# Rotary halves by way of DRAM: stores and shifted loads in place of products with a permutation matrix

## The chip, the cores and the metric

The program runs on 1 core of one Trainium2 chip. The metric is the device time of one execution, in microseconds (us); smaller is better. All arithmetic is float32, by way of pairs of float32r products where weights are involved.

## The reference, cut to what matters

Two layers of a hybrid backbone work on 128 context tokens and 512 latent tokens. Each layer projects the normalised input into the columns of four mixers: neighbourhood attention ("na"), windowed attention ("swa"), Fourier mixing, and differential attention ("df"). In "swa" and "df" the latent queries and keys are turned by an axial rotary embedding before the scores are formed:

```
def rope_1d(x, pos):
    ...
    x1, x2 = xf[..., :half], xf[..., half:]
    return jnp.concatenate([x1 * cos - x2 * sin, x2 * cos + x1 * sin], axis=-1).astype(x.dtype)

def axial_rope(x, rows, cols):
    h = x.shape[-1] // 2
    return jnp.concatenate([rope_1d(x[..., :h], rows), rope_1d(x[..., h:], cols)], axis=-1)
```

So each channel needs, beside itself, the channel half a group away. For "swa" heads of 64 channels the partners are 16 channels apart (blocks of 32), for "df" maps of 32 channels they are 8 apart (blocks of 16). The context tokens are not turned.

## The kernel before, in words

Activations lie transposed: channels on the 128 partitions, the 640 tokens along the free axis. `qk` holds 11 chunks of 128 channels. Every weight product is a chunk of 128 output channels: for each of 8 input chunks three float32r products (high and low parts of weight and input) over two halves of 320 tokens, `product` at L504. A weight unit comes from DRAM into `wst` (two slots), ScalarE copies its high part into `wr` (`weight_hi`, L851), VectorE subtracts to get the low part (`weight_lo`, L1118), and TensorE then uses it.

The order of every engine is written by hand, one function per engine, and semaphores join them. After the projection and the first Fourier step, the attention part of a layer runs over 30 pairs `p` of units (`PAIRS`): pairs 0 and 1 are the context tokens of "na", pairs 2 to 9 its latent tiles, then "swa" from 10, then "df" from 20. Between the small products of the pairs TensorE fills in 32 gate-and-branch jobs of 10 steps each (`fill`, 6 products of 128x320 a step). Pair 0 takes all of job 0, job 1 starts in pair 1 and job 2 in pair 3.

For each pair, TensorE issues: the transposes of the last pair's probabilities (`turn_probs`, L636), one step of fill, the values product of the last pair (`values`, L654), one step of fill, the scores of this pair (`scores`, L615 and L622), and the rest of the fill.

The rotation is done for seven chunks of `qk` (`TURNS`: two "swa" query chunks, the "swa" key chunk, four "df" chunks), one each in pairs 1 to 7. TensorE multiplies the chunk's 512 latent columns by a signed permutation from `con` (L760) into the PSUM tile `ss`. VectorE multiplies that by the sine (`rotate`, L1217) ahead of the pair's `outputs` and `maxima`, and behind them multiplies the chunk by the cosine and adds (`rotated`, L1222 and L1223). TensorE's scores of the pair wait until the PSUM tile has been read (`rot_read`), and the scores of pair 10 wait for all seven turns (`roped`).

ScalarE's order within a pair is: copies of the transposed probabilities to `pts` (L908), the tanh of a finished gate, then `jobs_hi` (the high part of the weights two jobs on, L851), then `exps` (the exponentials of this pair, L896). For pair 1, `jobs_hi` handles the weights of job 2, and stands ahead of the exponentials of pair 1. TensorE's first instruction of pair 2, the transposes of pair 1, waits for those exponentials (`s_exp`).

SyncE issues every transfer of the program on one queue, in program order: around the start of the attention part the rotary tables `rp` (L416), the five context key chunks `okT` (L420), the context values `ovt` (L422), and then in the loop over pairs the bias tiles (`pair_bias`, L382) and the weights two jobs ahead (`job_weight`, L368). The SyncE loop around the change reads:

```
for p in range(NP + 1):
    if p >= 2 and p + 1 < NP:
        pair_bias(l, p + 1)
    for n in starts_in(p):
        job_weight(l, n + 2)
        ahead = n + 3
```

Of the kernel before, what the change touches and what calls it, by code (L numbers as in the profile page):

```python
# [20 lines left out]
F32 = mybir.dt.float32  # L21
F32R = mybir.dt.float32r
ALU = mybir.AluOpType
ACT = mybir.ActivationFunctionType
AX = mybir.AxisListType

P = 128
DM = 1024
KD = DM // P
NCTX, NLAT = 128, 512  # L30
T = NCTX + NLAT
# [4 lines left out]
HD = 64  # L36
# [9 lines left out]
NA_Q, SWA_Q, DIFF_Q, NA_K, DIFF_K, SWA_K = 0, 2, 4, 6, 8, 10  # L46
# [38 lines left out]
NF = F_OF[NP]  # L85
# [80 lines left out]
def build(nc, xT, ada, adb, win, wgu, wo, wff, wfa, wfb, vec, cond, fgv, cst, rope, dft, bias, ckT, cvt,  # L166
          yT, okT, ovt):
    with ExitStack() as ctx:
        def sem(name):
            return ctx.enter_context(nc.semaphore(name))  # L170
# [58 lines left out]
        sel = st[:, 80:82]  # L229
        xs = nc.dram_tensor("xs", (P, KD, T), F32, kind="Internal").ap()  # L230

        lp = [ctx.enter_context(nc.psum_tensor(f"lp{i}", [P, 2, 512], F32)) for i in range(2)]
        ss = [ctx.enter_context(nc.psum_tensor(f"ss{i}", [P, 2, 512], F32)) for i in range(2)]
        sflat = [t[:, :, :].rearrange("p a b -> p (a b)") for t in ss]
# [36 lines left out]
        mods, mod_out = sem("mods"), sem("mod_out")  # L271
        turned, v_out = sem("turned"), sem("v_out")
        f1, f2, f3, f4, f_sin = [sem(n) for n in ("f1", "f2", "f3", "f4", "f_sin")]
        rot, rot_read, roped = sem("rot"), sem("rot_read"), sem("roped")
        s_ready, s_pre, s_exp, s_comb = sem("s_ready"), sem("s_pre"), sem("s_exp"), sem("s_comb")
        t_done, pt_out, pv_done, o_out = sem("t_done"), sem("pt_out"), sem("pv_done"), sem("o_out")
        sub_a, sub_s, sub_d = sem("sub_a"), sem("sub_s"), sem("sub_d")
# [63 lines left out]
        def rounds_next(l):  # L341
            return rounds_late(l) + 2 * AG_L

        TURNS = [(c, C_RS) for c in (SWA_Q, SWA_Q + 1, SWA_K)] + [(c, C_RD) for c in (DIFF_Q, DIFF_Q + 1, DIFF_K, DIFF_K + 1)]

        block = ctx.enter_context(nc.Block())

# [1 line left out]
        def _(sy):  # L349
# [47 lines left out]
            for l in range(L):  # L397
# [20 lines left out]
                    sy.wait_ge(drained[s], gate0(l))  # L418
                for n, c in enumerate((NA_K, NA_K + 1, DIFF_K, DIFF_K + 1, SWA_K)):
                    sy.dma_start(okT[l, :, n], qk[:, c, 0:NCTX]).then_inc(st_k, 16)  # L420
                sy.wait_ge(v_out, l * NV_TM + 5)
                sy.dma_start(ovt[l], V[:, 0, :]).then_inc(st_k, 16)  # L422

                ahead = 2
# [3 lines that stand above are left out]
                    for n in starts_in(p):  # L428
                        job_weight(l, n + 2)
                        ahead = n + 3  # L430

                sy.wait_ge(s_ready, 2 * NP * (l + 1))
                sy.wait_ge(st_k, 16 * 6 * (l + 1))
# [65 lines left out]
        def _(pe):  # L499
# [97 lines left out]
            def scores(l, p):  # L597

                kind, t, c = PAIRS[p]
                if p == 0:  # L600
                    pe.wait_ge(f4, 2 * l + 2)
                else:
                    pe.wait_ge(pt_out, l * NF + F_OF[p])
                if 1 <= p <= len(TURNS):
                    pe.wait_ge(rot_read, l * len(TURNS) + p)
                if p == TURN_NA - 1:
                    pe.wait_ge(roped, (l + 1) * len(TURNS))
                if p == 2:
                    pe.wait_ge(ld_ck, 16 * (l + 1))
                lo, n = span_of(kind, t)  # L610
                q0 = 0 if t is None else NCTX + t * P
                if n:
                    for u in range(2):
                        qc, kc, r, m, _ = unit(p, u)
                        pe.matmul(sflat[u][:, NLAT - n * P:NLAT], qk[r:r + m, qc, q0:q0 + P],  # L615
                                  qk[r:r + m, kc, NCTX + lo * P:NCTX + (lo + n) * P], start=True, stop=True)
                if p:

                    pe.wait_ge(o_out, l * NF + F_OF[p])
                for u in range(2):  # L620
                    qc, kc, r, m, cc = unit(p, u)
                    pe.matmul(sflat[u][:, NLAT:KEYS], qk[r:r + m, qc, q0:q0 + P],  # L622
                              qk[r:r + m, kc, 0:NCTX] if t is None else ck[r:r + m, cc, :], start=True, stop=True)\
                        .then_inc(s_ready, 1)
# [47 lines left out]
            for l in range(L):  # L672
# [79 lines left out]
                for p in range(NP + 1):  # L752
                    if p:
                        turn_probs(l, p - 1)
                    fill(l, p, "a")
                    if 1 <= p <= len(TURNS):

                        pe.wait_ge(pt_out, l * NF + F_OF[p - 1] + 1)
                        n = p - 1
                        pe.matmul(ss[0][:, 0, :], con[:, TURNS[n][1]:TURNS[n][1] + P], qk[:, TURNS[n][0], NCTX:T],  # L760
                                  start=True, stop=True).then_inc(rot, 1)
                    if p in (TURN_NA, TURN_SWA):
                        pe.wait_ge(pt_out, l * NF + F_OF[p])
                        turn_branch(l, p)
                        fill(l, p, "x")
                        pe.wait_ge(br_lo, l * PER_BR + (4 if p == TURN_NA else 6))
                    if p:
                        values(l, p - 1)
                    fill(l, p, "b")
                    if p < NP:  # L770
                        scores(l, p)
                    fill(l, p, "z")
# [310 lines left out]
        def _(ve):  # L1083
# [127 lines left out]
                        own.step(ve.tensor_reduce(mx, S[:, lo:KEYS], AX.X, ALU.max))  # L1211
                        ve.tensor_scalar(mx, mx, -(1.0 if kind == "na" else SC_DIFF), None, ALU.mult).then_inc(s_pre, 1)  # L1212

            def rotate(l, n):

                ve.wait_ge(rot, l * len(TURNS) + n + 1)
                ve.tensor_tensor(tmp[:, 0, 0:NLAT], ss[0][:, 0, :], rp[n >= 3][:, 1, :], ALU.mult).then_inc(rot_read, 1)  # L1217

            def rotated(l, n):
                c = TURNS[n][0]  # L1220
                ve.wait_ge(rot_read, l * len(TURNS) + n + 1)
                own.step(ve.tensor_tensor(tmp[:, 1, 0:NLAT], qk[:, c, NCTX:T], rp[n >= 3][:, 0, :], ALU.mult))  # L1222
                ve.tensor_tensor(qk[:, c, NCTX:T], tmp[:, 0, 0:NLAT], tmp[:, 1, 0:NLAT], ALU.add).then_inc(roped, 1)  # L1223
                ve.wait_ge(roped, l * len(TURNS) + n + 1)

            def sums(l, p):
# [51 lines left out]
            own.step(ve.memset(sqacc[:], 0.0))  # L1278
            ve.wait_ge(ld_c, 16)
            own.step(ve.tensor_reduce(sel, ident.rearrange("p (j r) -> p r j", j=4)[:, 0:2, :], AX.X, ALU.add))  # L1280
            for k in range(KD):
                sum_square(k + 1, k % 2)
            for l in range(L):
# [58 lines left out]
                for p in range(NP + 1):  # L1342
                    if p in (TURN_NA, TURN_SWA):
                        branch_lo(l, 1 if p == TURN_NA else 2)
                    if 1 <= p <= len(TURNS):
                        if p == 1:
                            ve.wait_ge(ld_r, 32 * (l + 1))
                        rotate(l, p - 1)
                    if p:
                        outputs(l, p - 1)  # L1350
                    if p < NP:
                        maxima(l, p)
                    if 1 <= p <= len(TURNS):
                        rotated(l, p - 1)
                    for place in ((p - 1, "z"), (p, "a"), (p, "x"), (p, "b")):
                        if place != (NP, "x"):
                            merge(l, ups_in(*place))
                    if p < NP:
                        sums(l, p)
                        jobs_lo(l, next_places(p))  # L1360
# [209 lines left out]
```

## Time and profile before

| | |
|---|---|
| Median of 3 runs | 2415.47 us (2413.92 to 2416.29) |
| The profiled execution's own time | 2418.01 us |
| Its span | 2416.2 us |
| TensorE products (PE) busy | 2299.5 us, 95% of the span |
| VectorE (DVE) busy | 939.8 us, 39% |
| ScalarE (ACT) busy | 712.1 us, 29% |
| Transfers (DMA) | 225.47 MB, 93 GB/s over the span |
| Mean granted TensorE clock | 0.979 of full speed |

PE is the engine of matrix products, PEld its weight loads, DVE VectorE, ACT ScalarE, SPq the issuing of transfers by SyncE. A chain of waits is followed back from the last instruction: at each step to what released it, or to the instruction before it on its engine. "DMA share" is the mean busy share of the core's 16 DMA engines; it can read slightly above 1. "To landing" is the time from the issue of a transfer to its semaphore.

### The profile page before, as it was taken

Reading aid. Unit: us, or ns where it says so; the run is one execution under the profiler, and the core shown is the slowest. Engines: PE = TensorE matmul, PEld = TensorE weight load, DVE = VectorE, ACT = ScalarE, POOL = GpSimd, SP = SyncE. Lnnn points to the kernel's source line nnn. Section 1 sums busy time; section 2 is a strip of 40 time slices with the busy share of each in tenths; the row PEclk is TensorE's granted clock in tenths of the full one; section 3 lists DMA queues with packets and bytes.
Section 4 is the critical chain, followed back from the end, with each engine's and each line's share of the span. In section 5 each row is a group of like instructions: output and inputs, shape, how many; then the busy total and the mean of one; then the engine's idle time right before and its main releaser. Section 6 shows DMA issues by size and latency. Waiting matters only on the chain.

```text
span 2416.2 us, 37051 instructions
## 1 busy us (share of the span) xinstructions
PE 2299.5 (95%) x15562; PEld 2171.6 (90%) x15562; DVE 939.8 (39%) x1712; ACT 712.1 (29%) x1059; POOL 0.2 (0%) x4
## 2 busy tenths in 40 slices
PE   5999999898999999999999999989989999999997
PEld 3899898787988999999989989978889899999997
DVE  4124545455345222232341245455543532222234
ACT  3223443333223221122232234433332232212221
POOL 0000000000000000000000000000000000000000
PEclk8999999999999999999999999999999999999998
DMA  6532311111332432122344233111114212222221
GB/s 263 215 130 92 110 60 44 44 44 44 105 139 88 135 109 90 60 72 80 143 157 172 82 105 96 47 39 55 44 57 157 70 61 78 87 69 70 69 83 65
DMA packets 63088, 225.47 MB, mean 93 GB/s; under 512 B 6144, under 2 KB 9728, under 8 KB 62848
## 3 DMA queue, kind: packets, MB, share of 16 engines
q1 hardware_dynamic: 62976, 223.88, 27.3%
q8 instruction: 82, 1.34, 0.2%
q14 instruction: 30, 0.25, 0.0%
HBM read 217.30 MB, written 6.55 MB: 93 GB/s over the span
## 4 chain that ended last, share of the span: by engine, by line
PE 88%; DVE 9%; issue 1%; ACT 1%; DMA 1%; SPq 0%; DVEq 0%; ACTq 0%
PE lp L504 72%; PE ss L654 4%; PE ss L615 3%; PE ss L636 2%; DVE st L1211 2%; PE ss L562 1%; DVE wr L1118 1%; DVE tmp L1171 1%; DVE prob L1237 1%; DVE mg L1175 1%; PE ss L622 1%; PE ss L570 1%; DMA adae<-adb 1%; PE ss L730 1%; PE ss L760 0%
## 5 line engine op out<-in xcount | busy, mean ns | idle before, releaser
L504 PE MATMUL lp<-H,wr 128*128 128x320 f32 x9792 | 1526.0, 314 | 57.7 <-DVE wr L1118 33.9
L504 PEld LDWEIGHTS lp<-H,wr 128*128 128x128 f32 x9792 | 1460.6, 190 | 81.8 <-issue 41.8
L1118 DVE TENSOR_TENSOR wr<-wst,wr 128x1024 fp32r<-128x1024 f32 (+2 forms) x236 | 318.7, 1351 | 416.5 <-ACT wr L851 414.4
L851 ACT ACTIVATE wr<-wst 128x1024 fp32r<-128x1024 f32 (+2 forms) x236 | 272.4, 1155 | 395.7 <-PE lp L504 393.6
L504 PEld LDWEIGHTS lp<-G,wr 128*128 128x128 f32 x2112 | 309.8, 188 | 0.8 <-issue 0.8
L504 PE MATMUL lp<-G,wr 128*128 128x320 f32 x2112 | 310.6, 309 | 0.0
L1143 DVE SCALAR_TENSOR_TENSOR x<-lp,mod,x 128x128 f32 (+1 forms) x144 | 54.5, 434 | 241.4 <-PE lp L504 241.4
L504 PE MATMUL lp<-BR,wr 128*128 128x320 f32 x768 | 132.5, 316 | 5.6 <-DVE tmp L1171 5.5
L504 PEld LDWEIGHTS lp<-BR,wr 128*128 128x128 f32 x768 | 114.2, 188 | 10.3 <-DVE tmp L1171 7.7
L908 ACT ACTIVATE pts<-ss 128x640 f32<-128x640 f32 (+3 forms) x120 | 64.9, 576 | 134.5 <-PE ss L636 134.5
L654 PEld LDWEIGHTS ss<-V,pts 128*128 128x128 f32 x720 | 91.4, 191 | 12.8 <-issue 6.2
L1420 DVE TENSOR_TENSOR tmp<-lp,tmp 128x640 f32<-128x640 f32 x44 | 36.3, 825 | 170.6 <-PE lp L504 170.6
L1251 DVE TENSOR_SCALAR otm<-ss,st 128x64 f32<-128x64 f32 x120 | 33.4, 283 | 171.7 <-PE ss L654 171.4
L896 ACT ACTIVATE prob<-ss,st 128x640 f32<-128x640 f32 (+1 forms) x88 | 59.9, 680 | 135.6 <-DVE st L1212 134.3
L1048 ACT ACTIVATE tmp<-lp 128x640 f32<-128x640 f32 x44 | 31.1, 706 | 232.3 <-PE lp L504 232.3
L654 PE MATMUL ss<-V,pts 128*128 128x64 f32 x720 | 97.4, 273 | 0.3
L896 ACT ACTIVATE prob<-sp,st 128x640 f32<-128x640 f32 (+3 forms) x72 | 51.4, 714 | 142.0 <-DVE st L1209 126.1
L876 ACT ACTIVATE tmp<-lp,vc 128x640 f32<-128x640 f32 x64 | 50.8, 793 | 121.8 <-PE lp L504 121.2
L1211 DVE TENSOR_REDUCE st<-ss 128x1 f32<-128x640 f32 (+1 forms) x88 | 59.4, 674 | 69.5 <-PE ss L622 69.5
L1027 ACT ACTIVATE tmp<-x 128x640 f32 (+1 forms) x32 | 23.7, 740 | 203.9 <-DVE x L1143 203.9
L636 PE MATMUL ss<-con,prob 128*128 128x128 f32 x456 | 65.9, 280 | 13.5 <-DVE prob L1237 13.3
L636 PEld LDWEIGHTS ss<-con,prob 128*128 128x128 f32 x456 | 53.9, 143 | 21.3 <-DVE prob L1237 20.3
(130 smaller groups left out, 1136.7 us busy)
## 6 DMA issues: line engine op xcount, KB each, us to landing
wst<-wff SPq DMA_DIRECT2D x88, 512.0 KB, 3.5
wst<-wgu SPq DMA_DIRECT2D x64, 640.0 KB, 3.9
sm<-adb SPq DMA_DIRECT2D x17, 2048.0 KB, 8.4
wst<-win SPq DMA_DIRECT2D x36, 512.0 KB, 3.6
wst<-wfa SPq DMA_DIRECT2D x16, 768.0 KB, 4.3
bt<-bias SPq DMA_DIRECT2D x32, 320.0 KB, 3.4
wst<-wfb SPq DMA_DIRECT2D x16, 640.0 KB, 4.0
adae<-adb SPq DMA_DIRECT2D x4, 2048.0 KB, 19.9
```

The source lines that it names most:

```text
L504: mm = pe.matmul(out[:, h, 0:TH], w[wi], act[:, ai, k, h * TH:(h + 1) * TH], start=first and i == 0, stop=last and i == 2)
L615: pe.matmul(sflat[u][:, NLAT - n * P:NLAT], qk[r:r + m, qc, q0:q0 + P], qk[r:r + m, kc, NCTX + lo * P:NCTX + (lo + n) * P], start=True, st ...
L636: mm = pe.transpose(sflat[u][:, j * P:(j + 1) * P], prob[:, u, j * P:(j + 1) * P], ident)
L654: mm = pe.matmul(sflat[f % 2][:, KEYS:KEYS + HD], pts[:, f % 2, j * P:(j + 1) * P], val, start=(j == 4 - n), stop=(j == 4))
L851: act.activation(wr[:, s, 0, 0:w], wst[:, s, 0:w], ACT.Copy).then_inc(w_hi[s], 1)
L876: act.activation(halves(tmp[:, 2 + n % 2, :]), lp[0][:, :, 0:TH], ACT.Tanh, bias=vc[:, i:i + 1], scale=0.5).then_inc(drained[0], 1)
L896: act.activation(prob[:, u, lo:hi], src, ACT.Exp, bias=nm[:, q:q + 1], scale=SC_DIFF if kind == "df" else 1.0, accum_out=rs[:, q:q + 1]).t ...
L908: act.activation(pts[:, f % 2, lo:KEYS], sflat[u][:, lo:KEYS], ACT.Copy).then_inc(pt_out, 1)
L1118: ve.tensor_tensor(wr[:, s, 1, 0:w], wst[:, s, 0:w], wr[:, s, 0, 0:w].bitcast(F32), ALU.subtract).then_inc(w_lo[s], 1)
L1143: m = ve.scalar_tensor_tensor(out=x[:, k, a:b], in0=lp[s][:, h, a - h * TH:b - h * TH], scalar=mod[:, gate + 2 * j + s, c:c + 1], in1=x[:, ...
L1211: own.step(ve.tensor_reduce(mx, S[:, lo:KEYS], AX.X, ALU.max))
L1420: ve.tensor_tensor(halves(tmp[:, s, :]), lp[1][:, :, 0:TH], halves(tmp[:, 2 + s, :]), ALU.mult)\
```

## The change

A scratch tensor `rq` in DRAM has 256 rows of 512 values for each of the seven turned chunks. SyncE stores the 512 latent columns of each chunk twice, so that each block of 32 ("swa") or 16 ("df") rows stands there two times in a row. These 14 stores of 256 KB a layer stand behind the `okT` stores and ahead of `ovt` and the weights of jobs 2 and 3. A load that starts half a block further on then brings the chunk back with the halves of each block exchanged, into `tmp[:, 0]`: 7 loads of 256 KB a layer, one in each of SyncE's places for pairs 1 to 7. The first waits for all 14 stores (`st_r`), each later one for the turn before it (`roped`). VectorE does the turn in pairs 2 to 8, all three operations behind `maxima`: the loaded rows times a sign per partition (`nsg`) times the sine, the chunk times the cosine, and a subtraction. The signs are two sums over columns of the permutation matrices at the start of the program. The product on TensorE and its waits are gone.

```
+        rq = nc.dram_tensor("rq", (7, 2 * P, NLAT), F32, kind="Internal").ap()
+        nsg = st[:, 86:88]
...
+        TURNS = [(c, HD // 2) for c in (SWA_Q, SWA_Q + 1, SWA_K)] + \
+            [(c, HD // 4) for c in (DIFF_Q, DIFF_Q + 1, DIFF_K, DIFF_K + 1)]
+        TURN_AT = 2
...
                 for n, c in enumerate((NA_K, NA_K + 1, DIFF_K, DIFF_K + 1, SWA_K)):
                     sy.dma_start(okT[l, :, n], qk[:, c, 0:NCTX]).then_inc(st_k, 16)
+                for n, (c, w) in enumerate(TURNS):
+                    to = rq[n].rearrange("(b i r) t -> i b r t", i=2, r=w)
+                    for i in range(2):
+                        sy.dma_start(to[i], qk[:, c, NCTX:T]).then_inc(st_r, 16)
                 sy.wait_ge(v_out, l * NV_TM + 5)
                 sy.dma_start(ovt[l], V[:, 0, :]).then_inc(st_k, 16)
...
+                    n = p + 1 - TURN_AT
+                    if 0 <= n < len(TURNS):
+
+                        w = TURNS[n][1]
+                        sy.wait_ge(st_r, 32 * len(TURNS) * (l + 1))
+                        if n:
+                            sy.wait_ge(roped, l * len(TURNS) + n)
+                        else:
+                            sy.wait_ge(br_lo, l * PER_BR + 2)
+                        sy.dma_start(tmp[:, 0, 0:NLAT], rq[n].rearrange("(b r) t -> b r t", r=2 * w)[:, w // 2:w // 2 + w, :])\
+                            .then_inc(ld_t, 16)
...
-                if 1 <= p <= len(TURNS):
-                    pe.wait_ge(rot_read, l * len(TURNS) + p)
...
-                    if 1 <= p <= len(TURNS):
-
-                        pe.wait_ge(pt_out, l * NF + F_OF[p - 1] + 1)
-                        n = p - 1
-                        pe.matmul(ss[0][:, 0, :], con[:, TURNS[n][1]:TURNS[n][1] + P], qk[:, TURNS[n][0], NCTX:T],
-                                  start=True, stop=True).then_inc(rot, 1)
...
-            def rotate(l, n):
-
-                ve.wait_ge(rot, l * len(TURNS) + n + 1)
-                ve.tensor_tensor(tmp[:, 0, 0:NLAT], ss[0][:, 0, :], rp[n >= 3][:, 1, :], ALU.mult).then_inc(rot_read, 1)
-
             def rotated(l, n):
-                c = TURNS[n][0]
-                ve.wait_ge(rot_read, l * len(TURNS) + n + 1)
-                own.step(ve.tensor_tensor(tmp[:, 1, 0:NLAT], qk[:, c, NCTX:T], rp[n >= 3][:, 0, :], ALU.mult))
-                ve.tensor_tensor(qk[:, c, NCTX:T], tmp[:, 0, 0:NLAT], tmp[:, 1, 0:NLAT], ALU.add).then_inc(roped, 1)
+                c, i = TURNS[n][0], int(n >= 3)
+                if n == 0:
+                    ve.wait_ge(ld_r, 32 * (l + 1))
+                ve.wait_ge(ld_t, 16 * (l * len(TURNS) + n + 1))
+                ve.scalar_tensor_tensor(out=tmp[:, 0, 0:NLAT], in0=tmp[:, 0, 0:NLAT], scalar=nsg[:, i:i + 1], in1=rp[i][:, 1, :],
+                                        op0=ALU.mult, op1=ALU.mult).then_inc(rot_read, 1)
+                ve.tensor_tensor(tmp[:, 1, 0:NLAT], qk[:, c, NCTX:T], rp[i][:, 0, :], ALU.mult).then_inc(rot_read, 1)
+                ve.wait_ge(rot_read, 2 * (l * len(TURNS) + n + 1))
+                ve.tensor_tensor(qk[:, c, NCTX:T], tmp[:, 1, 0:NLAT], tmp[:, 0, 0:NLAT], ALU.subtract).then_inc(roped, 1)
                 ve.wait_ge(roped, l * len(TURNS) + n + 1)
...
+            for i, c0 in enumerate((C_RS, C_RD)):
+                own.step(ve.tensor_reduce(nsg[:, i:i + 1], con[:, c0:c0 + P], AX.X, ALU.add))
```

SyncE's issues at the start of the attention part of a layer, before. `okT` and `ovt` are outputs, `wst<-wgu` the weights of jobs 2 and 3, `bt` the bias tiles.

```order
L416 DMA rp_63<-rope 128x1024
L416 DMA rp_64<-rope 128x1024
L420 DMA okT<-qk 128x128 x5
L422 DMA ovt<-V 128x640
L368 DMA wst<-wgu 128x1280 x2
L382 DMA bt<-bias 128x640 x4
L368 DMA wst<-wgu 128x1280
```

The same place in the changed kernel:

```order
L426 DMA okT<-qk 128x128 x5
L430 DMA rq<-qk 4x32x512 x6
L430 DMA rq<-qk 8x16x512 x8
L432 DMA ovt<-V 128x640
L374 DMA wst<-wgu 128x1280 x2
L450 DMA tmp<-rq 128x1x512
L388 DMA bt<-bias 128x640 x2
L450 DMA tmp<-rq 128x1x512
L388 DMA bt<-bias 128x640 x2
L374 DMA wst<-wgu 128x1280
```

Fourteen stores now stand ahead of `ovt` and of the two weight loads, and a load of `tmp` stands ahead of each further pair of bias tiles.

TensorE around pairs 1 and 2, before. `L504` is fill, `L636` the transposes, `L654` the values, `L622` scores.

```order
L504 MATMUL lp<-H,wr 128x320 x12
L636 MATMUL ss<-con,prob 128x128 x2
L504 MATMUL lp<-H,wr 128x320 x6
L760 MATMUL ss<-qk,con 128x512
L654 MATMUL ss<-V,pts 128x64 x2
L504 MATMUL lp<-H,wr 128x320 x6
```

And in the changed kernel:

```order
L525 MATMUL lp<-H,wr 128x320 x12
L655 MATMUL ss<-con,prob 128x128 x2
L525 MATMUL lp<-H,wr 128x320 x6
L673 MATMUL ss<-V,pts 128x64 x2
L525 MATMUL lp<-H,wr 128x320 x6
```

The product with the permutation is gone from its place ahead of the values; nothing else on TensorE moved.

## Rows read from the trace of the kernel before

**Rows 1.** The page: busy shares, and the chain that ended last by engine.
```profile
PE 2299.5 (95%) x15562; PEld 2171.6 (90%) x15562; DVE 939.8 (39%) x1712; ACT 712.1 (29%) x1059; POOL 0.2 (0%) x4
...
PE 88%; DVE 9%; issue 1%; ACT 1%; DMA 1%; SPq 0%; DVEq 0%; ACTq 0%
```

**Rows 2.** The chain in order of time, pairs 1 and 2 of each layer: start, us, what.
```profile
220.58 0.86 PE ss L760 x2
...
225.25 0.22 PE ss L636 x2
...
1412.28 0.22 PE ss L636 x2
```

**Rows 3.** VectorE by line: count, then busy, mean ns of one, idle before.
```profile
L1217 DVE TENSOR_TENSOR tmp<-ss,rp 128x512 f32<-128x512 f32 x14 | 9.7, 691 | 24.8 <-PE ss L760 24.8
```

**Rows 4.** Timeline of VectorE in pairs 4 and 5, layer 0: start, us, instruction, idle before.
```profile
247.53 0.69 DVE L1217 TENSOR_TENSOR tmp<-ss,rp 128x512 f32<-128x512 f32 x1 [0.73 <-PE ss L760]
248.59 0.28 DVE L1251 TENSOR_SCALAR otm<-ss,st 128x64 f32<-128x64 f32 x1 [0.37 <-PE ss L654]
...
258.54 0.69 DVE L1217 TENSOR_TENSOR tmp<-ss,rp 128x512 f32<-128x512 f32 x1 [3.06 <-PE ss L760]
```

**Rows 5.** Timeline of SyncE's issues, layer 0.
```profile
207.80 2.64 SPq L420 DMA_DIRECT2D okT<-qk  x5
...
211.02 1.20 SPq L368 DMA_DIRECT2D wst<-wgu  x2
231.04 12.32 SPq L382 DMA_DIRECT2D bt<-bias  x4
```

**Rows 6.** Issue to landing, min/median/max: weights of jobs 2, 3; layer 0, then 1.
```profile
DMA to landing us min/median/max: 6.4/6.9/7.4
DMA to landing us min/median/max: 5.9/6.4/6.9
```

**Rows 7.** Stretches: us, PE busy, clock, DMA share, GB/s.
```profile
211.00:213.00 2.00, 2.00 (x16) 1.00 1.08 371
213.00:215.00 2.00, 2.00 (x15) 1.00 1.04 334
215.00:217.00 2.00, 2.00 (x15) 1.00 0.91 374
...
1218.00:1223.00 5.00, 5.00 (x36) 1.00 0.87 346
```

**Rows 8.** The page: the queue, and issues to landing (KB each, median us).
```profile
q1 hardware_dynamic: 62976, 223.88, 27.3%
...
dfs<-dft SPq DMA_DIRECT2D x2, 2048.0 KB, 10.2
...
ck<-ckT SPq DMA_DIRECT2D x2, 320.0 KB, 10.1
```

**Rows 9.** Timeline of ScalarE in pair 1 of layer 0.
```profile
219.96 1.27 ACT L851 ACTIVATE wr<-wst 128x1280 fp32r<-128x1280 f32 x1
...
223.81 0.37 ACT L896 ACTIVATE prob<-ss,st 128x128 f32<-128x128 f32 x1 [2.58 <-DVE st L1212]
```

**Rows 10.** Stretches around a pause of TensorE, columns as in rows 7.
```profile
594.00:596.00 2.00, 0.00 (x0) 0.96 0.00 0
596.00:598.00 2.00, 1.43 (x5) 0.50 0.28 33
598.00:600.00 2.00, 2.00 (x10) 0.50 0.79 297
600.00:602.00 2.00, 2.00 (x12) 0.50 0.03 5
602.00:604.00 2.00, 2.00 (x14) 0.83 0.00 0
```

**Rows 11.** Timeline of TensorE: the two pauses of 4 us.
```profile
596.57 3.57 PE L504 MATMUL lp<-H,wr 128*128 128x320 f32 x12 [4.30 <-DVE wr L1118]
...
744.45 15.84 PE L504 MATMUL lp<-H,wr 128*128 128x320 f32 x91 [3.95 <-DVE H L1411]
```

More of the change, by code:

```diff
@@ L273, in build @@
         f1, f2, f3, f4, f_sin = [sem(n) for n in ("f1", "f2", "f3", "f4", "f_sin")]
-        rot, rot_read, roped = sem("rot"), sem("rot_read"), sem("roped")
+        st_r, ld_t, rot_read, roped = sem("st_r"), sem("ld_t"), sem("rot_read"), sem("roped")
         s_ready, s_pre, s_exp, s_comb = sem("s_ready"), sem("s_pre"), sem("s_exp"), sem("s_comb")
@@ L342, in rounds_next @@
             return rounds_late(l) + 2 * AG_L
-        TURNS = [(c, C_RS) for c in (SWA_Q, SWA_Q + 1, SWA_K)] + [(c, C_RD) for c in (DIFF_Q, DIFF_Q + 1, DIFF_K, DIFF_K + 1)]
+        TURNS = [(c, HD // 2) for c in (SWA_Q, SWA_Q + 1, SWA_K)] + \
+            [(c, HD // 4) for c in (DIFF_Q, DIFF_Q + 1, DIFF_K, DIFF_K + 1)]
+        TURN_AT = 2
         block = ctx.enter_context(nc.Block())
@@ L1344, in _ @@
                         branch_lo(l, 1 if p == TURN_NA else 2)
[L1345 to L1348, printed above, removed]
                     if p:
@@ L1352, in _ @@
                         maxima(l, p)
-                    if 1 <= p <= len(TURNS):
-                        rotated(l, p - 1)
+                    if 0 <= p - TURN_AT < len(TURNS):
+                        rotated(l, p - TURN_AT)
                     for place in ((p - 1, "z"), (p, "a"), (p, "x"), (p, "b")):
```

## The prediction

> **What bounds the kernel now.** I read the page first: PE is busy 95% of the span and the chain that ended last lies 88% on it [rows 1]. DVE and ACT have room. So a product taken off PE is worth its time on the chain, and any new wait of PE costs its full length. The chain in order of time shows the product with the permutation as a piece of 0.86 us, directly between a fill step and the values product, with no wait beside it [rows 2]. DVE's half of the turn is 0.69 us an operation and lies beside PE's work; before it DVE idles, 24.8 us in all [rows 3]. The queue of transfers comes next, because the change puts most of its work there: SyncE issues everything in one order, and at the start of the attention part the engines of the queue are busy back to back, share 1.08, 1.04 and 0.91 from 211 to 217 us [rows 7]. Last I read who waits for what lies in that queue: ACT turns the weights of job 2 into their high part at 219.96 us, and only then computes the exponentials of pair 1 [rows 9].
>
> **The product goes.** It is on the chain seven times in each of two layers: 14 x 0.86 = 12.0 us saved [rows 2]. The wait for `pt_out` ahead of it stays with the values product; no stall stood there.
>
> **DVE.** Three operations of 0.69 us a turn before [rows 3] and three after, of the same width. What changes is the place: all three stand behind the maxima, so 0.69 us more lies between maxima and outputs. In pair 4, one of the fullest, DVE idled 0.73 + 0.37 us there [rows 4]. Of that idle time 0.86 us goes with PE's product, but 0.69 us of DVE work leaves the same stretch (the old sine product) and comes back ahead of it: 1.10 - 0.86 = 0.24 us stay. Priced at nothing; if this cover is gone, it costs some 0.2 us a pair. Pair 1 loses its turn and pair 8 gains one, in a stretch with no turn's product of PE to lose. The two column sums at the start are DVE work while the first loads are still under way: nothing.
>
> **The stores.** They are issued from about 210.5 us (after `okT`, 207.80 + 2.64) at about 0.5 us each, the rate of `okT` [rows 5]; so the two weight loads are issued 7 us later than 211.02. What counts is when the queue reaches them. That it serves in order is seen where `ck`, 320 KB, was issued behind `dfs`, 2048 KB: it took 10.1 us to land, where `dfs` took 10.2 [rows 8]. One store is 262,144 bytes in rows of 2048. The engines' rate is taken from the stretch in which SyncE stored `x`: 346 GB/s at a share of 0.87 are 24.9 GB/s for each of 16 [rows 7]. The page's whole queue gives less, 223.88 MB in 27.3% of 16 engines' span, 21.2 GB/s [rows 8]; that is the slow end. How many engines share one store is what no row of before shows, since each transfer of before has 128 rows as the first count on both sides. The stores have 4x32x512 and 8x16x512. Two ends: all 16 engines, 0.66 us a store; or one engine for each of the 4 (or 8) pieces, 262,144 / (4 x 24.9) = 2.63 us (1.32 us). I take the second: a transfer is one list of pieces under its first count, and pieces are what can be handed out whole; of 4 pieces 12 engines get nothing. And I take it that the same first engines serve each of them, so that the stores queue up. Then a layer's stores take 6 x 2.63 + 8 x 1.32 = 26.3 us.
>
> By this rule, which the Trainium skill states (DMA: Bandwidth & Descriptors, section on why a DMA increments its semaphore by 16 and not by 1), a transfer runs on the largest number of engines up to 16 that divides the slowest dimension of both sides, and on the lowest-numbered ones. That gives 4 and 8 here, the same sum; with the 16 engines of the other end the time would be that of rival B. No row of before tests it.
>
> **What waits for the stores.** The engines were busy from before the first store to the landing of job 2's weights, at 211.0 + 6.4 = 217.4 us in layer 0 and 1398.0 + 5.9 = 1403.9 us in layer 1 [rows 5, 6] (the start of layer 1's is 1187.0 us after layer 0's). So 26.3 us of stores ahead of them move this landing to 243.7 and 1430.2 us. ACT waits there: 1.27 us for the high part, 0.37 us for the first exponentials [rows 9], and with 0.1 us for signals PE's transposes may start 1.8 us (rounded up) after the landing, at 245.5 and 1432.0 us. PE would have come to them at 225.25 - 0.86 = 224.4 us and at 1412.28 - 0.86 = 1411.4 us [rows 2]. **Stall:** 21.1 + 20.6 = 41.7 us. ACT's slack does not help: it is already in these differences.
>
> **The clock.** After 4.30 us without work PE ran at 0.50 of its clock, the lower level of 1.2 GHz, from its first product at 596.57 to 602, and in part until 604 [rows 10, 11]; some 5.8 us at half rate lose 2.9 us. The pause before 744.45 us is the other of this length [rows 11]. With an idle stretch of 21 us in each layer I take 2.7 us each, 5.4 us.
>
> **The loads.** Job 3's weights are 1.6 us behind job 2's, and the first load of `tmp` behind those (SyncE waits for the stores' landing, then issues it): 2.63 us, landing near 248 us. DVE comes to the first turn some 1 us behind the issue of the bias tiles at 231.04 us, which the first maxima of pair 2 release: 5.8 + 1 - 0.86 = 5.9 us after the transposes at full clock [rows 2, 5], and more at half, so not before 251 us. No second stall. Later loads are issued behind a turn and used 8 us on, a pair being 10.1 us long (258.54 - 247.53, less 0.86) [rows 4] and a turn 2.1 us. Bias tiles and weights are issued when DVE releases their buffers, as before. The wait of SyncE for `st_r` in pair 1's place has nothing behind it before the bias tiles of pair 3, which in the old kernel too went out at 231.04 us, when their buffer came free [rows 5].
>
> **Sum:** -12.0 + 41.7 + 5.4 = +35.1 us on the profiled execution's own 2418.0 us: 2453.1 us. The median of the runs lies 2.5 us below that execution, so I predict 2450.6 us for the median.
>
> **The rivals.** A is the forecast, its own range 2443 to 2463 us. Low end: the clock costs 2 us a layer, and each landing comes 3 us earlier. High end: at 21.2 GB/s the stores take 30.9 us, 4.6 us more in each layer, and the clock 3 us more in all.
>
> B: every store is spread over all 16 engines, or each lands on other engines than the last. Then 14 x 0.66 = 9.2 us stand ahead of the weights; the landings are 226.6 and 1413.1 us, PE's transposes at 228.4 and 1414.9 us, the stalls 4.0 + 3.5 = 7.5 us, the clock between nothing and 5.4 us. -12.0 + 7.5 + (0 to 5.4) gives 2411 to 2416.4 us for the median: no change that can be told. For it: shares of 1.0 in every busy stretch [rows 7]; against it: those are of transfers of 128 first rows.
>
> C, the other side: the weights do not stand behind the stores, because what is ahead of them in the queue is done in time; it decides at a landing of 222.6 us, so with less than 5.2 us of stores ahead. Then only the product's 12.0 us count: 2403.5 us. Against it: even on 16 engines the stores are 9.2 us, and `ck` behind `dfs` [rows 8]. The Trainium skill has this order too (the same page, on queues, rings and completion order): an engine consumes the descriptors of one ring in order.
>
> D: the loads come late for DVE in each pair. Bias tiles and weights (640 KB each, 1.6 us each) and 2.63 us of load plus some 1.7 us until the signal are 7.6 us in the fullest pairs against the 8 us there are. If a landing takes 3 us more than that in the pairs with weights, four or so of seven in a layer, DVE's outputs and PE's scores come 1 to 2 us late in each: 8 to 15 us more, near 2462 us.
>
> E: the change does not do what it says, as the turned values might come from another place and PE keep a product. The order of instructions excludes that; no chance of its own.
>
> **How the numbers follow.** A 0.79, B 0.09, C 0.04, D 0.08. A holds most because the stall needs only two things: fewer engines, and the order of the queue. The time is A's. The range 2440 to 2468 us takes in A's bounds and D; B and C, 0.13, lie outside below, and 0.05 above. About 0.2% (4.8 us) is what a measurement of this kernel can tell from no change. Faster 0.06 (C, and 0.02 of B), same 0.07 (the rest of B), slower 0.87 (A and D).
>
> **What the profile after would show.** PE's busy time less some 12 us of products; a wait of 18 to 24 us ahead of the transposes of pair 1 in each layer, put down to ACT; before it ACT waiting for a DMA of `wst`; the landing of the `wgu` loads of jobs 2 and 3 some 25 us from issue where it was 6; a DMA share near 0.25 to 0.5 from 215 to 238 us, with 100 to 200 GB/s, in place of 1.0; the granted clock at 0.5 after the wait; no wait of DVE for `tmp` in pairs 2 to 8. I am wrong if the share stays at 1.0 while the stores run (B), if ACT shows no wait for `wst` (C), or if DVE waits for DMA in each pair (D).

## The result, and the profile after

The changed kernel takes 2456.24 us (median of 4 runs, 2453.92 to 2461.59); the kernel before, run beside it, 2414.91 us (4 runs, 2413.92 to 2416.29). The ratio is 1.0174, 95% interval 1.0155 to 1.0193. The forecast was 2450.6 us with a range of 2440 to 2468. The profiled execution took 2458.07 us, with a mean granted clock of 0.969 against 0.979.

The page of the changed kernel: busy shares and the chain that ended last by engine.

```profile
PE 2291.3 (93%) x15534; PEld 2169.0 (88%) x15534; DVE 940.9 (38%) x1714; ACT 712.2 (29%) x1059; POOL 0.2 (0%) x4
...
PE 84%; DVE 9%; SPq 2%; DMA 2%; issue 1%; ACT 1%; DVEq 0%; ACTq 0%
```

PE has 28 matmuls fewer than in [rows 1] (each product with the permutation counts as two records) and is busy 8.2 us less, yet its share of the chain fell from 88 to 84%. What took the place is SPq, up from 0 to 2%, and DMA, up from 1 to 2%. PE's waits show the stall (engine, line, what it waited for: us in total, times, longest us):

```profile
PE ss L655 <- ACT prob L909: 46.5, 2, 24.6
PE lp L525 <- DVE wr L1131: 35.2, 20, 4.3
```

The first row is new, one wait in each layer; the second was 33.9 us in the kernel before. The timelines of layer 0 show how it comes about; first SyncE's issues (start, us, instruction, count):

```profile
206.23 2.72 SPq L426 DMA_DIRECT2D okT<-qk  x5
208.99 24.63 SPq L430 DMA_DIRECT2D rq<-qk  x14
233.66 1.13 SPq L432 DMA_DIRECT2D ovt<-V  x1
234.84 2.77 SPq L374 DMA_DIRECT2D wst<-wgu  x2
243.24 0.57 SPq L450 DMA_DIRECT2D tmp<-rq  x1
```

Then ScalarE and TensorE, the time that each sat idle and what ended it in brackets:

```profile
245.59 1.27 ACT L864 ACTIVATE wr<-wst 128x1280 fp32r<-128x1280 f32 x1 [27.10 <-DMA wst<-wgu]
...
247.26 0.82 PE L655 MATMUL ss<-con,prob 128*128 128x128 f32 x2 [24.56 <-ACT prob L909]
```

The weights of job 2 are issued at 234.84 us, where it was 211.02 [rows 5]. ACT waits 27.10 us for them. Only behind their high part come the exponentials of pair 1, and PE, which wants to transpose these, waits 24.56 us; in layer 1 it is 46.5 - 24.56 = 21.9 us. The wait's row names ACT, but ACT's own row names the DMA: a reader who stops at the first would look at the wrong engine.

Stretches around the wait (us, PE busy, clock, DMA share, GB/s):

```profile
213.00:215.00 2.00, 2.00 (x16) 1.00 0.25 86
...
225.00:227.00 2.00, 0.00 (x0) 0.70 0.54 121
227.00:229.00 2.00, 0.00 (x0) 0.50 0.50 146
229.00:231.00 2.00, 0.00 (x0) 0.50 0.47 135
233.00:235.00 2.00, 0.00 (x0) 0.50 0.53 204
...
247.00:249.00 2.00, 1.74 (x7) 0.50 0.16 57
249.00:251.00 2.00, 2.00 (x10) 0.50 0.02 8
...
253.00:255.00 2.00, 2.00 (x16) 0.97 0.03 8
```

Where the transfers of before ran at shares of 0.91 to 1.08 and 334 to 374 GB/s [rows 7], the stores of four pieces run at 0.25 and 86 GB/s (0.26 and 96 to 101 in the two rows of the same length after it), those of eight at about 0.5. By the rule of the Trainium skill (DMA: Bandwidth & Descriptors, section on why a DMA increments its semaphore by 16 and not by 1) a transfer runs on the largest number of engines up to 16 that divides the slowest dimension of both sides, here 4 and 8; the trace agrees, with shares of 0.25 and 0.53. After the wait PE runs at 0.50, the lower level of 1.2 GHz, from its return at 247.26 to about 253 us: 5.7 us at half rate lose 2.9 us. The rows of layer 1 read the same (return at 1452.37 us, 0.50 up to 1458).

**The sum.** 46.5 us of waits, 5.8 us of clock and -12.0 us of products are +40.3 us; the two profiled executions differ by 2458.07 - 2418.01 = 40.1 us. That this closes is in part luck: it leaves out two losses that e0 and e5 below show, and the execution of before was a long one. A second profile of the kernel before (e7) took 2413.51 us, 44.6 us less than the changed kernel. Against that one PE sits idle 165.0 us in place of 116.7, 48.3 us more: the 46.5 us, 1.3 us more of waits for the low part of a weight (35.2 against 33.9 us) and 0.5 us of small ones. PE is busy 3.7 us less (2291.3 against 2295.0), where -12.0 + 5.8 would be 6.2: some 2.5 us more went to the clock in other places.

### The profile page after: what moved, and what is told of

Same layout as the page of the kernel before. It is cut to its first block, busy times and chain, and to the rows that moved or that the text cites. A ratio compares the mean times of both kernels' runs of the same rounds, so it can differ in the third digit from the quotient of the medians.

```text
span 2456.3 us, 37045 instructions
## 1 busy us (share of the span) xinstructions
PE 2291.3 (93%) x15534; PEld 2169.0 (88%) x15534; DVE 940.9 (38%) x1714; ACT 712.2 (29%) x1059; POOL 0.2 (0%) x4
## 4 chain that ended last, share of the span: by engine, by line
PE 84%; DVE 9%; SPq 2%; DMA 2%; issue 1%; ACT 1%; DVEq 0%; ACTq 0%
PE lp L525 70%; PE ss L673 4%; PE ss L634 3%; PE ss L655 2%; SPq L430 2%; DVE st L1224 2%; PE ss L583 1%; DVE wr L1131 1%; DVE tmp L1184 1%; DVE prob L1250 1%; DVE mg L1188 1%; PE ss L591 1%; DMA wst<-wgu 1%; PE ss L641 1%; DMA adae<-adb 1%
## 5 line engine op out<-in xcount | busy, mean ns | idle before, releaser
L525 PE MATMUL lp<-H,wr 128*128 128x320 f32 x9792 | 1528.8, 315 | 59.1 <-DVE wr L1131 35.2
L655 PE MATMUL ss<-con,prob 128*128 128x128 f32 x456 | 65.5, 278 | 60.0 <-ACT prob L909 46.5
```

Of the source, the lines that this page charges most:

```text
L525: mm = pe.matmul(out[:, h, 0:TH], w[wi], act[:, ai, k, h * TH:(h + 1) * TH], start=first and i == 0, stop=last and i == 2)
L655: mm = pe.transpose(sflat[u][:, j * P:(j + 1) * P], prob[:, u, j * P:(j + 1) * P], ident)
```

## The experiments

Ratios are to the kernel before on the same chip: for e0 to e3 its median there was 2414.07 us (17 runs), for e4 to e7 2413.99 us (8 runs). The theory is the forecast's: stores on few engines, ahead of the weights in one queue.

### e0: no transfers at all

```
-                for n, (c, w) in enumerate(TURNS):
-                    to = rq[n].rearrange("(b i r) t -> i b r t", i=2, r=w)
-                    for i in range(2):
-                        sy.dma_start(to[i], qk[:, c, NCTX:T]).then_inc(st_r, 16)
...
-                        sy.dma_start(tmp[:, 0, 0:NLAT], rq[n].rearrange("(b r) t -> b r t", r=2 * w)[:, w // 2:w // 2 + w, :])\
-                            .then_inc(ld_t, 16)
...
-                ve.wait_ge(ld_t, 16 * (l * len(TURNS) + n + 1))
```

> Stores and loads are left out, so the turn uses whatever tmp holds (the turned values are wrong). Theory (the product is worth its place on the chain, everything else is the queue): no wait of PE for ACT in pair 1, DVE never waits for tmp, 12 us below the kernel before: 2403 us. Rival (the moved VectorE work costs something too): 2406 to 2412 us.

2407.09 us (8 runs, 2406.02 to 2409.24), ratio 0.9972 [0.9961, 0.9983]; no wait of PE for ACT. So the whole loss of the change comes with the transfers: 2456.24 - 2407.09 = 49.2 us. But the gain that is left is 7.0 us, not the products' 12.0. That is the rival's number, and its mechanism has a part in it. The timelines show VectorE making the low part of a weight and PE waiting for it, first in e7 (the kernel before), then in e0:

```profile
286.68 1.49 DVE L1118 TENSOR_TENSOR wr<-wst,wr 128x1280 fp32r<-128x1280 f32 x1
288.23 1.14 PE L504 MATMUL lp<-H,wr 128*128 128x320 f32 x6 [0.36 <-DVE wr L1118]
```

```profile
281.34 1.49 DVE L1116 TENSOR_TENSOR wr<-wst,wr 128x1280 fp32r<-128x1280 f32 x1
282.89 1.15 PE L510 MATMUL lp<-H,wr 128*128 128x320 f32 x6 [1.03 <-DVE wr L1116]
```

Behind the maxima of pair 7 VectorE now runs three operations of the turn and not two, and only then the low part of a weight, for which PE already waited 0.36 us. The wait becomes 1.03 us, in each layer and in every run with the later turns: 1.3 us in all. These 1.3 us are all that PE is idle longer than in e7 (118.0 against 116.7 us). The rest of the missing 5 us is busy time, and comes under e5.

### e1: the same bytes in stores of 128 rows

```
-                    to = rq[n].rearrange("(b i r) t -> i b r t", i=2, r=w)
...
-                        sy.dma_start(to[i], qk[:, c, NCTX:T]).then_inc(st_r, 16)
+                        sy.dma_start(rq[n, i * P:(i + 1) * P, :], qk[:, c, NCTX:T]).then_inc(st_r, 16)
```

> The same 14 stores of the same bytes, but each writes 128 rows in one run, so its first count is 128 on both sides; the loads are unchanged, and bring back rows of the wrong partners (the turned values are wrong). Theory (the first count sets how many engines share a store): the DMA share is near 1.0 while they run, 9.2 us a layer in place of 26.3; PE waits 2 to 6 us for ACT in pair 1; 2408 to 2416 us. Rival (number of bytes, or of issues, or the writing of DRAM as such): the wait of 22 to 25 us stays and the time is 2456 us.

2418.74 us (10 runs, 2416.06 to 2423.08), ratio 1.0019 [1.0009, 1.0029]. Its stretches, its timeline of PE and its waits:

```profile
211.00:213.00 2.00, 2.00 (x16) 1.00 1.06 398
213.00:215.00 2.00, 2.00 (x15) 1.00 1.05 404
...
227.00:229.00 2.00, 2.00 (x10) 0.50 0.05 17
```

```profile
226.10 0.82 PE L654 MATMUL ss<-con,prob 128*128 128x128 f32 x2 [4.06 <-ACT prob L908]
```

```profile
PE ss L654 <- ACT prob L908: 8.1, 2, 4.1
```

The bytes and the number of stores are the same; their first count has changed, and with it the place of the rows in `rq` (one run in place of blocks), and 37.5 us of the loss are gone: share 1.05 at 404 GB/s in place of 0.25 at 86. This is what rival B described (stalls of 4.0 and 3.5 us; measured 8.1 in all), and 2.7 us above the top of what I expected. A wait of 4 us already brought the clock down to 0.50 behind it, but the top of rival B had 5.4 us for that; it had nothing for the low part's 1.3 us and the clock elsewhere. Even stores at full speed are no gain here.

### e2: narrow stores behind the weights

The 14 stores, as they are, move from ahead of `ovt` to SyncE's place for pair 1, behind the weights of jobs 2 and 3:

```
+                    if p == 1:
+                        for n, (c, w) in enumerate(TURNS):
+                            to = rq[n].rearrange("(b i r) t -> i b r t", i=2, r=w)
+                            for i in range(2):
+                                sy.dma_start(to[i], qk[:, c, NCTX:T]).then_inc(st_r, 16)
```

> The 14 stores are issued behind ovt and the weights of jobs 2 and 3, ahead of the first load. Theory (the queue serves in order): the wait for wst in pair 1 is gone; now the first load of tmp comes late, some 19 us after DVE wants it in pair 2, SyncE is held up by st_r until about 245 us and sends the bias tiles of pair 3 late, and PE waits some 14 us for its scores of pair 3 in each layer, with 2.7 us for the clock: 2403 + 2 x 17 = 2437 us. Rival (only the order against the weights counts, the loads are covered): 2403 us.

2441.28 us (4 runs, 2439.84 to 2442.82), ratio 1.0112 [1.0095, 1.0129]. ACT no longer waits for `wst`, and yet the time is near the theory's 2437 and far from the rival's 2403. The timelines of VectorE and TensorE:

```profile
249.33 0.75 DVE L1233 SCALAR_TENSOR_TENSOR tmp<-tmp,st,rp 128x512 f32<-128x512 f32 x1 [20.79 <-DMA tmp<-rq]
```

```profile
252.17 0.80 PE L642 MATMUL ss<-ck,qk 64*128 64x128 f32 x4 [15.84 <-DVE otm L1265]
```

The order in the queue decides who waits, and the time stays lost: now the first turn waits 20.8 us for the load, which waits for all 14 stores, and in DVE's order the outputs stand behind the turn and PE's scores behind these (31.4 us in both layers). Few engines for so many bytes are what is short; moving the stores as a block only moves the victim.

### e3: one copy of each chunk

```
-                    for i in range(2):
+                    for i in range(1):
...
-                        sy.wait_ge(st_r, 32 * len(TURNS) * (l + 1))
+                        sy.wait_ge(st_r, 16 * len(TURNS) * (l + 1))
...
-                        sy.dma_start(tmp[:, 0, 0:NLAT], rq[n].rearrange("(b r) t -> b r t", r=2 * w)[:, w // 2:w // 2 + w, :])\
+                        sy.dma_start(tmp[:, 0, 0:NLAT], rq[n].rearrange("(b r) t -> b r t", r=2 * w)[:, 0:w, :])\
```

> Each chunk is stored once (7 stores a layer), and the load brings the rows back where they were (the turned values are wrong). Theory (13.2 us fewer of engine time a layer ahead of the weights, the stall shrinks by as much): PE's waits for ACT of 24.6 and 21.9 us become 11 and 9 us, 2456 - 26 = 2430 us. Rival (a fixed cost of writing DRAM and waiting for it): less than 10 us in all come back, 2446 us or more.

2431.24 us (4 runs, 2429.05 to 2435.91), ratio 1.0076 [1.0059, 1.0093]. The waits:

```profile
PE ss L655 <- ACT prob L909: 20.8, 2, 10.7
```

Half the store bytes take 46.5 - 20.8 = 25.7 us off the waits, 12.9 a layer, where half of 26.3 us is 13.2. The stall goes with the bytes on few engines, in proportion.

### e4: stores and loads on GpSimd's queue

The loops of stores and of loads leave SyncE for a GpSimd block with the same waits, the stores behind the last drain of the projection (`drained`):

```
+        @block.gpsimd
+        def _(gp):
+            for l in range(L):
+                for s in range(2):
+                    gp.wait_ge(drained[s], gate0(l))
+                for n, (c, w) in enumerate(TURNS):
+                    to = rq[n].rearrange("(b i r) t -> i b r t", i=2, r=w)
+                    for i in range(2):
+                        gp.dma_start(to[i], qk[:, c, NCTX:T]).then_inc(st_r, 16)
...
```

> All stores and loads of the turns are issued by GpSimd, which has nothing else to do, so SyncE's order is that of the kernel before. The turned values are right. Theory (the stall is the weights standing behind the stores in one queue): the wait for wst in pair 1 is gone or below 3 us; the first load may come some 2 us late for DVE in pair 2; 2405 to 2415 us. Rival (the same few engines serve both queues, and the weights wait there all the same): a wait of 10 us or more in each layer, 2435 us or more.

2429.94 us (4 runs, 2428.99 to 2433.61), ratio 1.0064 [1.0047, 1.0081]: neither theory's number, and mine missed by 15 us. PE waits 18.3 us for the exponentials, 10.1 of them in layer 0. The timelines of POOL, SyncE and ScalarE, and three stretches:

```profile
200.56 8.99 POOL L512 DMA_DIRECT2D rq<-qk  x14 [200.11 <-ACT qk L989]
...
209.95 13.35 SPq L426 DMA_DIRECT2D okT<-qk  x5
...
223.82 1.18 SPq L374 DMA_DIRECT2D wst<-wgu  x2
...
233.45 1.27 ACT L868 ACTIVATE wr<-wst 128x1280 fp32r<-128x1280 f32 x1 [12.66 <-DMA wst<-wgu]
...
205.00:207.00 2.00, 2.00 (x11) 1.00 0.90 138
...
209.00:211.00 2.00, 2.00 (x12) 1.00 1.08 216
211.00:213.00 2.00, 2.00 (x17) 1.00 0.79 132
```

GpSimd had all 14 stores out within 9 us, and yet SyncE's five `okT` issues, 2.64 us before [rows 5], now took 13.35 us; so the weights went out at 223.82 us, still 12.8 us late. The share is 0.90 at only 138 GB/s while GpSimd's stores alone are under way (205 to 207 us, ahead of SyncE's first issue of the stage at 207.61), 1.08 at 216, 0.79 at 132: the engines are occupied without moving much. Issued by SyncE, those of four pieces had a share of 0.25 to 0.27 and those of eight about 0.53, so here they did not stay on the same few engines, and this run changes more than the queue. A queue of its own did not keep the stores from the weights. This fits what the Trainium skill says (DMA: Bandwidth & Descriptors, section on issuing engines not being separate DMA queues), that transfers of all issuers run on the same 16 engines and interleave; the trace agrees as far as the lost time goes, with 12.66 us of wait for the weights. Why SyncE's issue itself is held up is left open.

### e5: paced stores

Each turn gets a semaphore of its own, its load waits for its own two stores only, the turns come one pair later (`TURN_AT = 3`), the stores of turns 0 to 2 go out in pair 1 behind the weights, and each later turn's in a pair of its own:

```
-        TURN_AT = 2
+        TURN_AT = 3
...
-                        sy.wait_ge(st_r, 32 * len(TURNS) * (l + 1))
+                        sy.wait_ge(st_n[n], 32 * (l + 1))
...
+                    for n in {1: (0, 1, 2), 3: (3,), 4: (4,), 5: (5,), 6: (6,)}.get(p, ()):
+                        store_turn(n)
```

> Each turn's stores signal a semaphore of their own; SyncE issues those of the three swa chunks behind the weights of jobs 2 and 3, and those of one df chunk in each of the places of pairs 3 to 6; the turns run in pairs 3 to 9. The turned values are right. Theory (engine time of the stores costs nothing where no weight or load is wanted behind it): no wait of PE for ACT in pair 1, no wait of DVE for tmp over 1 us, the time of the run without transfers, 2407 us (2404 to 2410). Rival (few engines are so slow that bias tiles or weights come late in the full pairs, 2.6 us of store, 2.6 of load and 3.2 of others in 10.1): 2415 us or more.

2405.64 us (5 runs, 2405.34 to 2406.28), ratio 0.9964 [0.995, 0.9978]. It computes what the kernel before computes and is the fastest of all: 8.4 us under the kernel before, 50.6 us under the change. SyncE's timeline:

```profile
208.98 0.46 SPq L435 DMA_DIRECT2D ovt<-V  x1
209.49 1.02 SPq L375 DMA_DIRECT2D wst<-wgu  x2
210.55 11.48 SPq L432 DMA_DIRECT2D rq<-qk  x6
...
229.00 0.56 SPq L453 DMA_DIRECT2D tmp<-rq  x1
...
241.33 1.26 SPq L432 DMA_DIRECT2D rq<-qk  x2
```

The weights leave at 209.49 us; PE has no wait for the exponentials and DVE none for `tmp`. The same narrow stores, the same bytes, cost nothing that can be told from the run without transfers (2407.09 us), once nothing urgent stands behind them. The run changes three things at once, the order against the weights, the portions and the later turns, and does not say what each is worth.

Here the larger missing part of the products' 12.0 us can be read. The timeline of PE and the stretches of e5 at the wait of 2.95 us for the low part of a weight:

```profile
468.27 3.56 PE L530 MATMUL lp<-H,wr 128*128 128x320 f32 x12 [2.95 <-DVE wr L1136]
...
468.00:472.00 4.00, 3.73 (x15) 0.57 0.48 164
1648.00:1652.00 4.00, 3.17 (x13) 0.66 0.50 167
```

and the same piece in e7, a second profile of the kernel before:

```profile
473.36 2.03 PE L504 MATMUL lp<-H,wr 128*128 128x320 f32 x12 [2.95 <-DVE wr L1118]
...
468.00:472.00 4.00, 2.41 (x17) 1.00 0.00 0
472.00:476.00 4.00, 2.64 (x19) 1.00 0.43 128
```

The pause is the same, 2.95 us; behind it the granted clock stays at 1.00 in e7 and falls to the lower level in e5, and 12 products take 3.56 instead of 2.03 us (3.19 instead of 2.03 in layer 1). That is 2.7 us. The waits of PE for `wr` are 35.2 us in all in e5 and 33.9 in e7, the 1.3 us of the moved VectorE work. -12.0 + 2.7 + 1.3 = -8.0 us, against a measured difference of the two profiled executions of 2406.28 - 2413.51 = -7.2 us; the other 0.8 us are spread. In e0 the same 12 products take 3.56 us (3.03 in layer 1), and PE's busy time is 7.9 us below e7's (2287.1 against 2295.0) and not 12.0. So the clock takes the larger part of the missing gain and the moved VectorE work 1.3 us.

### e6: stores of eight pieces first

```
-                for n, (c, w) in enumerate(TURNS):
+                for n, (c, w) in sorted(enumerate(TURNS), key=lambda k: k[1][1]):
```

> The eight stores of 8x16x512 are issued ahead of the six of 4x32x512. The turned values are right. Theory (in the changed kernel packets took longer while engines 4 to 7 ran ahead with the second kind beside engines 0 to 3 with the first, which is the 3 us by which the first stall was longer than the sum said): without that overlap the waits of PE for ACT are 21 us each, 2450 us. Rival (the packets are slower for another reason): 2454 to 2458 us, as before.

2455.56 us (4 runs, 2453.68 to 2456.57), ratio 1.0173 [1.0156, 1.019]: not to be told from the changed kernel's 2456.24. The trace says more, in PE's waits and in the stretches:

```profile
PE ss L655 <- ACT prob L909: 42.3, 2, 21.8
```

```profile
213.00:215.00 2.00, 2.00 (x16) 1.00 0.53 204
...
225.00:227.00 2.00, 0.00 (x0) 0.50 0.26 102
```

With the eight-piece stores first each kind runs at its own rate in layer 0, 204 GB/s at 0.53 and 102 at 0.26 (in layer 1 the four-piece ones run at 72 to 102 GB/s), and the waits are 42.3 us, the forecast's 41.7 within 0.6. In the changed kernel's order a stretch between 225 and 231 us moves only 121 to 146 GB/s at shares of 0.47 to 0.54. A likely reading is that engines 5 to 8, idle during the four-piece stores, run ahead into the eight-piece ones, so that stores of both kinds are under way at once and hold each other up; that was argued from these stretches, and no run separates it from other causes. The 4.2 us that it seems to cost in waits do not show in the medians, which are 0.7 us apart: the waits are the theory's number, the time is the rival's. Of the two profiled executions one is the shortest of e6's four (2453.68 us), the other the second longest of the changed kernel's (2458.07 us), so these 4.2 us may lie between executions and not between orders.

### e7: the kernel before, once more

> The kernel before, profiled once more. Its first profiled execution took 2418.0 us, where 17 others took 2412.5 to 2416.9; the run without transfers was 7.0 us faster than the median and 11.1 us than that execution. If that execution was long by a late landing at the start and by dips of the clock, this one takes about 2414 us, with the same 12 us of products on the chain; if the product is worth 12 us in every run, the difference of the medians should have been 12 us, and this one takes 2418 us again.

2413.51 us (one run), granted clock 0.981, so the first of the two alternatives. PE's busy time:

```profile
PE 2295.0 (95%) x15562; PEld 2168.1 (90%) x15562; DVE 939.7 (39%) x1712; ACT 711.8 (30%) x1059; POOL 0.2 (0%) x4
```

The execution that the forecast worked from, 2418.01 us, was a long one: PE was idle as long in both (116.7 us) and busy 4.5 us longer in that one, at a clock of 0.979. The same kernel differs by this much between executions.

## Why the prediction was right, and where it was off

- **What bounds the kernel** held. PE's chain is the time, and every new wait of PE was paid in full: of the 44.6 us between the changed kernel and e7, 48.3 are PE's idle time and -3.7 its busy time.
- **The product goes**, -12.0 us: the products are gone and their time with them, but the kernel without any transfers gains 7.0 us and the best one 8.4. The step left out what a shift of PE's work can do to the clock: behind an unchanged pause of 2.95 us the 12 products take 3.56 us in e0 and e5 and 3.30 in the changed kernel, and 2.03 us in e7 (2.47 in the first profile of before). It weighs 2.7 us of 12 in e5. In the changed kernel the next pause of this length goes the other way (2.04 us, where e7 has 3.57), and the clock away from the stalls costs some 2.5 us more than in e7.
- **DVE** at nothing: this term was put too low, by 1.3 us. The step looked at the outputs behind the turn and not at the low part of a weight behind it, where PE's wait grew from 0.36 to 1.03 us in each layer (e0). For the outputs it held. The idle time ahead of the outputs in pair 4 was forecast at 0.24 us; the timeline of the changed kernel has it at 0.28, so there the cover just holds:

```profile
270.79 0.28 DVE L1264 TENSOR_SCALAR otm<-ss,st 128x64 f32<-128x64 f32 x1 [0.28 <-PE ss L673]
```

- **The stores**: of the two ends the forecast took the right one, 4 and 8 engines (e1 shows the other end, 37.5 us away), and the same ones each time: four stores were issued by 211.84 us, at some 2.6 us each, and the share behind that stays at 0.25 to 0.27. e3 halves the stores and takes off 12.9 us a layer. The rate of 24.9 GB/s an engine was 102 / 4 = 25.5 where one kind ran undisturbed (e6). The sum of 26.3 us a layer is the term that was mis-sized most: the stall was forecast at 41.7 us (21.1 and 20.6) and measured 46.5 (24.6 and 21.9). The trace shows a slow stretch of some 6 us between the two kinds of stores, and e6, without it, has 42.3; but as e6 takes the same time in the median, the cause of the 4.8 us stays open.
- **Issue** at 0.5 us each, the weights 7 us later than 211.02: wrong. The 14 issues took 24.63 us and the weights were issued 23.8 us later. It did not touch the sum much, since the engines were busy for as long as SyncE was held; whether the weights would have come sooner had SyncE been free was not tried by itself. But it makes the sign that I named wrong: the weights landed 10.7 to 11.9 us from issue, not 25, because most of the wait now lies ahead of the issue. The changed kernel's transfers of the weights of jobs 2 and 3 in layer 0:

```profile
DMA to landing us min/median/max: 10.7/11.3/11.9
```

- **What waits**: right in place and order. ACT's 27.10 us for `wst`, then PE 247.26 - 245.59 = 1.7 us after the landing, where 1.8 was put.
- **The clock**, 2 x 2.7 us: measured 2.9 in each layer. The rows it was taken from [rows 10, 11] add up to 6.1 us at half rate rather than 5.8.
- **The loads** hidden: the first turn runs at 255.93 us with no wait, and no wait of DVE for `tmp` appears. SyncE waits 10.6 us in all for the stores ahead of the first load, and nothing urgent stands behind it.
- **The rivals.** B's mechanism is that of e1, so it is what full width gives, at 2418.74 us where 2411 to 2416.4 was worked out. C is that of e5 (2405.64 against the 2403.5 worked out for it), but needs the weights ahead of the stores, which the change does not do. D's mechanism appears only in e2, where the stores end late.
- **The size**: 2450.6 against 2456.24 us, 5.6 us too low. The forecast change was 35.1 us; it is 41.3 us between the medians and 44.6 us between the changed kernel's profiled execution and e7. Of these last 9.5 us, 4.8 are the stall, 2.5 the clock away from the stalls, 1.3 the wait for the low part, 0.4 the clock behind the stalls and 0.5 small waits. The first execution of before, 4.5 us longer than e7, hides about half of this in a comparison with it; that part is luck.

## What to carry to other kernels

Before a transfer is put into a queue, read two things: how many engines its first count lets it use, and what critical load is issued behind it. Here the first made 26 us of what could be 9, the second turned it into two pauses of PE; the wide shape (which the turn cannot use as it stands) gave most of the loss back but no gain, another queue gave more than half of it, and what made a gain was to put the urgent loads first and to hand out the stores in portions, each consumer waiting only for its own. And a product that is taken away is worth its time on the chain less what the work moved in its place delays and what the shift loses at the clock: here 7 to 8 us of 12. When work is moved to a later place on another engine, look at everything that stands behind that place, not only at the next thing.

## What the runs showed that I had not expected

- **Issuing blocks.** SyncE issues a transfer in about 0.5 us as long as the engines keep up (five `okT`: 2.72 us), but 14 stores on few engines took it 24.63 us in the changed kernel, 23.33 in e2, 19.54 in e6, and six of them 11.48 us in e5; the 14 wide stores of e1 took 9.11 us. Whoever stands behind in SyncE's program order is held as well; what holds the issue was not tried by itself.
- **Two kinds of narrow stores in a row** moved 121 to 146 GB/s at a share near 0.5 in layer 0, where those of eight pieces alone give 204 at 0.53 and those of four 102 at 0.26. Layer 1 has the same stretch (130 to 145 GB/s at 0.43 to 0.55).
- **A second queue did not insulate**: with the stores issued by GpSimd the five `okT` issues of SyncE took 13.35 us, at shares of 0.79 to 1.08; the rate began at 132 to 216 GB/s and was 297 to 328 later.
- **The same pause, another clock**: after 2.95 us of waiting, in layer 0, 12 products took 2.03 us in e2 and e7, 2.35 in e3, 2.46 in e4, 2.47 in the first profile of before, 3.30 to 3.56 in e0, e1, e5, e6 and the changed kernel. Even one execution has both: e2 takes 3.57 us at the same place in layer 1. These differ in when the pause falls; what decides was not tried.
